# Order of value tiles, of modulation products and of head sums in a two-block transformer kernel

**Trace summary.** One profiled execution on the slowest core, in us unless ns is written; L12 is line 12 of the kernel. 1 busy time (PEld: TensorE's weight loads), 2 busy tenths in 40 slices (PEclk: granted clock), 3 DMA queues, 4 the chain that ended last, 5 costly groups with the idle time before them and its releaser, 6 DMA issues.

```text
span 2123.4 us, 23380 instructions
## 1 busy us (share of the span) xinstructions
PE 1932.5 (91%) x9286; PEld 1384.9 (65%) x9286; DVE 816.5 (38%) x1504; ACT 296.3 (14%) x712; POOL 68.0 (3%) x122
## 2 busy tenths in 40 slices
PE   8999999999999999998999999999999986666675
PEld 5586465788888885684788888886888632212221
DVE  6697696667778324128321102126122200000001
ACT  2200281210101001006200000014001100000000
POOL 1011000000000001000000000000000000000000
PEclk9999999999999999999999999999999887888888
DMA  9455303334444135320344534442365799999997
GB/s 355 168 202 184 119 1 118 111 142 182 152 159 159 55 143 112 126 92 21 102 153 151 179 128 139 150 144 74 130 234 232 294 420 422 422 422 422 422 422 303
DMA packets 86019, 422.72 MB, mean 199 GB/s; under 512 B 9840, under 2 KB 9968, under 8 KB 60912
## 3 DMA queue, kind: packets, MB, share of 16 engines
q1 hardware_dynamic: 70416, 364.10, 44.7%
q0 software_dynamic: 15520, 57.45, 7.8%
HBM read 420.47 MB, written 2.95 MB: 199 GB/s over the span
## 4 chain that ended last, share of the span: by engine, by line
PE 73%; DMA 18%; DVE 7%; issue 1%; ACT 1%; SPq 1%; DVEq 0%; ACTq 0%
PE ps L708 28%; DMA ring<-in_up 9%; PE ps L730 7%; DMA ring<-in_gate 6%; PE ps L947 6%; PE ps L843 4%; PE ps L1325 3%; PE ps L752 3%; PE ps L762 3%; PE ps L792 3%; PE ps L783 2%; PE ps L1040 2%; PE ps L1058 2%; PE ps L1082 2%; DVE small L2057 1%
## 5 line engine op out<-in xcount | busy, mean ns | idle before, releaser
L708 PE MATMUL ps<-xn,ring 128*128 128x256 f32 (+1 forms) x1376 | 308.2, 385 | 3.0 <-ACT xn L1437 1.7
L708 PEld LDWEIGHTS ps<-xn,ring 128*128 128x128 f32 x1376 | 260.5, 190 | 49.0 <-issue 10.4
L708 PE MATMUL ps<-big,ring 128*128 128x256 f32 x736 | 162.9, 384 | 11.3 <-DMA ring<-in_memkv 9.8
L1325 PE MATMUL ps<-ring,aux 128*32 128x512 f32 x616 | 110.0, 704 | 59.7 <-DMA ring<-in_up 31.0
L708 PEld LDWEIGHTS ps<-big,ring 128*128 128x128 f32 x736 | 141.1, 192 | 32.0 <-DMA ring<-in_memkv 9.8
L708 PE MATMUL ps<-aux,ring 128*128 128x257 f32 x704 | 153.4, 380 | 0.0
L708 PEld LDWEIGHTS ps<-aux,ring 128*128 128x128 f32 x704 | 133.6, 190 | 19.1 <-issue 0.4
L2335 DVE TENSOR_TENSOR work<-work,ps 128x512 f32<-128x512 f32 x8 | 8.3, 1043 | 346.9 <-PE ps L1325 346.9
L947 PE MATMUL ps<-ring,xn 128*128 128x512 f32 x256 | 114.9, 605 | 5.5 <-ACT xn L1441 4.0
L1821 DVE SCALAR_TENSOR_TENSOR aux<-aux,scond 128x1024 f32<-128x1024 f32 x84 | 103.0, 1277 | 5.5 <-DMA aux<-in_ada 5.5
L1325 PEld LDWEIGHTS ps<-ring,aux 128*32 128x32 f32 x616 | 24.0, 120 | 122.7 <-issue 122.7
(11 more groups left out here) (349 smaller groups left out, 2732.4 us busy)
## 6 DMA issues: line engine op xcount, KB each, us to landing
ring<-in_gu SPq DMA_DIRECT2D x88, 512.0 KB, 3.3
aux<-in_ada POOLq DMA_DIRECT2D x80, 512.0 KB, 4.7
ring<-in_gate SPq DMA_DIRECT2D x40, 1024.0 KB, 23.5
ring<-in_up SPq DMA_DIRECT2D x37, 1024.0 KB, 25.9
ring<-in_wqkv SPq DMA_DIRECT2D x48, 512.0 KB, 4.5
ring<-in_down SPq DMA_DIRECT2D x32, 704.0 KB, 4.1
ring<-in_win SPq DMA_DIRECT2D x44, 512.0 KB, 3.2
hT<-in_up SPq DMA_DIRECT2D x16, 1024.0 KB, 23.7
```

The source lines that it names most:

```text
L708: mm = pe.matmul(ps[:, bank(s, c), 0:T], ring[:, slot(s.u0, j), k * P:(k + 1) * P], rhs(kk), start=kk == 0, stop=kk == nk - 1)
L1325: mm = pe.matmul(ps[o:o + 32, (4, 5, 7)[part], :], lhs(k, e), srcs[e][:, a * UNIT + h * 512:a * UNIT + (h + 1) * 512], start=k == 0, stop= ...
```

**Old kernel.**

| | before |
|---|---|
| time, median of 3 runs | 2128.96 us (2123.52 to 2129.01) |
| profiled execution, its time / its span | 2126.17 us / 2123.4 us |
| TensorE (PE) busy | 1932.5 us, 91% |
| VectorE (DVE) busy | 816.5 us, 38% |
| ScalarE (ACT) busy | 296.3 us, 14% |
| chain that ended last | PE 73%, DMA 18%, DVE 7%, issue 1%, ACT 1% |
| granted TensorE clock, mean | 0.959 of full speed |

**Task.**

```python
for i in range(2):                      # x, ctx: 256 tokens x 1024 each
    sh_m, sc_m, g_m, sh_f, sc_f, g_f = split(silu(c) @ ada_w[i] + ada_b[i], 6)   # modulation, latent; same for c_ctx
    xn = rmsnorm(h, norm_mix[i]) * (1 + sc_m) + sh_m
    xc = rmsnorm(hc, norm_mix[i]) * (1 + csc_m) + csh_m
    if i == 0:
        y, yc = diff_attention(xn, xc, ...)           # q, k, v of both; each head's output: rmsnorm, then @ wo
    else:
        y, _ = neighbourhood_attention(xn, xc, ...)   # v = (xc, xn) @ wqkv[:, 2048:]
    h = h + g_m * y
    h = h + g_f * swiglu(rmsnorm(h, norm_ffn[i]) * (1 + sc_f) + sh_f)
    # i == 0 only: hc likewise
# second block: conv and latent attention, attention to a memory, 16 experts of 1024 x 1024 x 3 matrices
```

**Patch.** Four edits, none of which adds or drops an instruction of arithmetic:

- `v1` computes the context tiles 0 and 1 of both weight halves, then the latent tiles 2 and 3 of both. Its wait for the shifted latent tokens stands ahead of tile 4 of the stage, not 2. A half's four units are released after tiles 5 and 7, not 3 and 7 (`closes`).
- In the last pair of `qk0` VectorE does one modulation unit, not two, ahead of the closing addition, and two behind it.
- In `wo0h` the second modulation unit stands behind the fourth gated addition (j = 3), not the third (j = 2).
- TensorE turns the sums of the first head group one step of the attention loop sooner.

```diff
+        if self.closes:
+            if c in self.closes:
+                return "used", self.u0 + (self.closes.index(c) + 1) * us
+            return "chunk", self.k0 + c + 1 - sum(e < c for e in self.closes)
...
-Stage("v1", ("wqkv1", 16), 8, 8, "A", share=(4, 4)),
+Stage("v1", ("wqkv1", 16), 8, 8, "A", share=(4, 4), closes=(5, 7)),
...
+        v1_order = [(g, q) for tiles in ((0, 1), (2, 3)) for g in range(2) for q in tiles]
...
-            def tokens(s, lhs, ntile, after=None, inside=None):
+            def tokens(s, lhs, order, after=None, inside=None):
+                seen = -1
+                for c, (g, q) in enumerate(order):
+                    if g > seen:
+                        seen = g
+                        for j in range(4):
+                            landed(s.u0, 0, 4 * g + j)
                     s0 = slot(s.u0, 4 * g)
+                    bank_free(s, 0, c)
...
-                    if name == "da" and i == b + 2:
+                    if name == "da" and i == b + 1:
                         norm_stat("suba")
...
-                steps[2, 0] = lambda: pe.wait_ge(s_nA, NORM["n2l"]["a0"] + 8)
+                steps[4, 0] = lambda: pe.wait_ge(s_nA, NORM["n2l"]["a0"] + 8)
...
-                    mod_products(n, n + mods[m] - mods[m] // 3)
+                    first = mods[m] - mods[m] // 3 if m < 6 else 1
+                    mod_products(n, n + min(first, mods[m]))
                     dve.wait_ge(s_used, s.u0 + 2 * (m + 1))
                     plus(qk[:, c0 + 2 * m, lat], p[:, LAT:TOK], half).then_inc(s_freeD, 1)
-                    mod_products(n + mods[m] - mods[m] // 3, n + mods[m])
+                    mod_products(n + min(first, mods[m]), n + mods[m])
...
-                if j % 2 == 0:
-                    mod_products(MOD_EARLY + 8 + j // 2, MOD_EARLY + 9 + j // 2)
+                if j in (0, 3):
+                    mod_products(MOD_EARLY + 8 + j // 3, MOD_EARLY + 9 + j // 3)
```

More of the change, by code:

```diff
@@ L70, with __init__ @@
     readers = []
-    def __init__(self, name, weights, units, chunks, owner, width=UNIT, share=None, halves=0, plain=0, paired=False):
+    def __init__(self, name, weights, units, chunks, owner, width=UNIT, share=None, halves=0, plain=0, paired=False,
+                 closes=None):
         self.name, self.weights, self.units, self.chunks, self.owner, self.width = (
@@ L75, in __init__ @@
         self.share, self.halves, self.plain = share, halves, plain
+        self.closes = closes
         self.paired = paired or owner == "AD"
@@ L103, in plan @@
         Stage("down0", ("down0", 0), 12, 6, "D", WIDE, paired=True),
-        Stage("down0h", ("down0", 12), 4, 4, "D", WIDE, halves=2), Stage("v1", ("wqkv1", 16), 8, 8, "A", share=(4, 4)),
+        Stage("down0h", ("down0", 12), 4, 4, "D", WIDE, halves=2), Stage("v1", ("wqkv1", 16), 8, 8, "A", share=(4, 4), closes=(5, 7)),
         Stage("q1", ("wqkv1", 0), 8, 8, "A"), Stage("k1", ("wqkv1", 8), 8, 8, "AD"),
@@ L932, in mod_steps @@
                 return between
-            def tokens(s, lhs, ntile, after=None, inside=None):
[L937 to L940, removed]
-                    s0 = slot(s.u0, 4 * g)
[L942 to L952, removed]
+            def tokens(s, lhs, order, after=None, inside=None):
[5 more added lines that the diff above has]
+                            landed(s.u0, 0, 4 * g + j)
+                    s0 = slot(s.u0, 4 * g)
+                    bank_free(s, 0, c)
+                    for k in range(KC):
+                        if inside and (c, k) in inside:
+                            inside[c, k]()
+                        mm = pe.matmul(ps[:, bank(s, c), 0:512], lhs(k, q),
+                                       ring[:, s0:s0 + 4, k * P:(k + 1) * P], start=k == 0, stop=k == KC - 1)
+                    computed(s, c, mm)
+                    if after:
+                        after(c)
             def norm_sums(name):
@@ L1129, in first_norm @@
                 (norm_sums if c == 0 else norm_stat)("n0", *([stats2[:, 0, :]] if c else []))
-            tokens(st["memva"], lambda k, q: memG[:, k, q * P:(q + 1) * P], 2, first_norm)
-            tokens(st["memvb"], lambda k, q: memG[:, k, q * P:(q + 1) * P], 2,
+            tokens(st["memva"], lambda k, q: memG[:, k, q * P:(q + 1) * P], [(0, 0), (0, 1)], first_norm)
+            tokens(st["memvb"], lambda k, q: memG[:, k, q * P:(q + 1) * P], [(0, 0), (0, 1)],
                    inside={(1, 0): lambda: norm_bc("n0"), (1, 2): lambda: mod_rows(0), (1, 5): lambda: mod_turn(0)})
@@ L1142, in _ @@
             banks_read(st["v0"])
-            tokens(st["v0"], lambda k, q: xn[:, k, q * P:(q + 1) * P], 4, rotate_two)
+            tokens(st["v0"], lambda k, q: xn[:, k, q * P:(q + 1) * P], [(g, q) for g in range(2) for q in range(4)],
+                   rotate_two)
             all_read(st["v0"])
@@ L1161, in value_steps @@
                 steps[1, 3] = lambda: norm_stat("n2l")
-                steps[2, 0] = lambda: pe.wait_ge(s_nA, NORM["n2l"]["a0"] + 8)
+                steps[4, 0] = lambda: pe.wait_ge(s_nA, NORM["n2l"]["a0"] + 8)
                 return steps
-            tokens(st["v1"], lambda k, q: xn[:, k, q * P:(q + 1) * P], 4, lambda c: norm_bc("n2l") if c == 1 else None,
-                   value_steps())
+            tokens(st["v1"], lambda k, q: xn[:, k, q * P:(q + 1) * P], v1_order,
+                   lambda c: norm_bc("n2l") if c == 1 else None, value_steps())
             rows(st["q1"], lambda k: xn[:, k, lat], LAT)
@@ L1621, in _ @@
             to_values = lambda c: vv[:, c % 4, (c // 4) * 512:(c // 4 + 1) * 512]
-            copy_out(st["v1"], to_values, only=range(1))
+            to_values1 = lambda c: vv[:, v1_order[c][1], v1_order[c][0] * 512:(v1_order[c][0] + 1) * 512]
+            copy_out(st["v1"], to_values1, only=range(1))
             group_sums("n2l")
-            copy_out(st["v1"], to_values, only=range(1, 2))
+            copy_out(st["v1"], to_values1, only=range(1, 2))
             shift("n2l")
-            copy_out(st["v1"], to_values, only=range(2, 8))
+            copy_out(st["v1"], to_values1, only=range(2, 8))
             copy_out(st["q1"], lambda c: qk[:, c, lat], scale=0.125)
```

**Forecast.** TensorE, busy 91% of the span, was taken to set the pace; shorter waits gave 4.0 + 0.9 + 0.8 + 1.9 = 7.6 us off 2128.96 us, so 2121.4 us, between 2115.5 and 2127.5.

**Effect.** New time over old: 0.9949, so faster.

The changed kernel takes 2115.3 us (median), the kernel before 2125.48 us over its eight runs: ratio 0.9949, interval 0.994 to 0.9957. One of the eight runs of the changed kernel was in a slow state (2841.52 us at a mean granted clock of 0.667); the median counts it, the ratio leaves it out, and over the other seven runs the median is 2114.74 us. So the gain is 10.2 us by the medians and 10.8 us by the ratio, against 7.6 us forecast. The forecast started from the median of three runs, 2128.96 us; over eight runs the kernel before is 3.5 us faster than that.

The account below looks back on a forecast made before the run.

Parts of the forecast that it names:

- Value tiles: In v1, two further context tiles ahead of TensorE's 4.00 us wait for the shifted latent tokens cover it: about 4.0 us saved.
- the four waits: TensorE's waits for short VectorE or ScalarE chains at the changed places; their shrinking was claimed as the whole gain, 7.6 us.
- Closing addition of the first layer's last pair ahead of a modulation pair: End of qk0: the addition can start when TensorE's last product is done, near 183.7 not 184.59: about 0.9 us.
- Head sums turned one step sooner: First attention: sums turned ahead of some 1 us of value products, so VectorE's chain to wo0 starts sooner: about 0.8 us.
- Addition ahead of a modulation pair in the first layer's output projection: In wo0h, sums of squares wait 1.98 us for an addition behind a 2.47 us modulation pair; addition first: about 1.9 us.
- Everything later shifts with it.: After the edited places: everything later, expert loads included, hangs on this chain and should shift with it; no separate size.
- The base: Whole kernel: the starting time before the change, 2128.96 us, from which the forecast of 2121.4 us was counted down.

**Why the prediction was right about the waits and wrong about what they cost.**

The main cause of the gain is the wait in the second layer's values. Moving it two tiles later saved 4.00 us of idle TensorE time and about 3 us of matmuls at half clock behind it: the 96 instructions after it took 44.17 us with the wait and 41.20 us without. With that edit alone the kernel went from 2125.16 to 2119.19 us (ratio 0.9964); with the other three edits alone it went to 2122.07 us (0.9986); with all four, on another occasion, from 2125.48 to 2115.3 us (0.9949).

- **Value tiles: "about 4.0 us saved".** The step that failed, and with it the premise that the gain is what the four waits shrink by. The wait itself was read rightly: two more context tiles cover the wait for the shifted latent tokens, and the next stage did not wait for its weights although ring slots were released later (its first 128 instructions took 27.64 us before and after). But the term counted only the idle time in front of the matmuls and put their speed behind it at no change, without a reason. The row that the forecast read as a wait also had four instructions in 3.75 us, against sixteen in 7.11 us elsewhere: some 0.9 us each, not 0.44. That was the half clock, on the line that was quoted. Measured by the starts of the same instructions in the traces before and after, the term is 7.0 us. The Trainium skill, "TensorE: Matmul & The Clock Gate", section "HAM oscillation — how this bites in real kernels", describes this for waits on a DMA between bursts of matmuls: the next burst starts with the clock at half. The traces agree for this wait on ScalarE. In the three kernels that had its 4.00 us of idle time, the 96 matmuls after it took longer than 41.20 us: by 2.97 us in the kernel before, by 3.32 us with the values alone in their old order, and by 1.74 us with the new order and the wait alone put back. With the wait moved, or filled with eight instructions of no use, the granted clock stayed at 1.00 and they took 41.20 and 41.47 us.
- **Closing addition of the first layer's last pair ahead of a modulation pair: 0.9 us.** Right: TensorE's wait went from 1.50 to 0.56 us, and the products that moved behind it delayed nothing: the start of the values, and the first scores of the attention, came 1.59 us earlier in the changed trace alike (0.66 us of which it was already ahead before this edit).
- **Head sums turned one step sooner: 0.8 us.** Right: VectorE's wait for them went from 2.08 to 1.19 us, and the chain behind it shifted whole.
- **Addition ahead of a modulation pair in the first layer's output projection: 1.9 us.** Right in kind; 0.7 us too small in the changed trace, but not in every trace. From the first sum of squares to the next matmul of the projection it was 385.28 - 381.68 = 3.60 us and is 379.68 - 378.68 = 1.00 us. The wait of 1.98 us had split one group of 16 instructions into 14 and 2, and the last two took 0.55 us to the next matmul. With the values in their old order the step was 2.6 us as well. In the other two kernels with this edit (the value wait put back, idle or filled) it was 1.9 us, as forecast: there the group still waited twice for ScalarE, about 0.2 us each, and took 1.70 us and 1.73 us instead of 1.00 us.
- **"Everything later shifts with it."** Right on the whole. At the start of the second block's mixing stage, 1546.1 us in the kernel before, the changed trace is 11.76 us ahead, and it ends 9.7 us ahead. The 2.1 us between the two lie behind that and do not follow the change: from there to the end it took 577.3 us before and 579.4 us after in the profiled executions, and 574.2 to 575.6 us in the four kernels with parts of the change undone or altered.
- **The base.** The forecast of 2121.4 us was counted down from 2128.96 us, the median of three runs that lay between 2123.52 and 2129.01 us; over eight runs it is 2125.48 us. Of the 6.1 us between forecast and time, 3.5 us are this, and 2.6 us are missing gain. Another 25 runs of the kernel before gave 2125.16 us, so the three lay high by chance.

The traces add up to 0.9 + 0.9 + 2.6 + 7.0 = 11.4 us, and the ratio says 10.8 us (9.1 to 12.8 us). The parts measured alone agree: by their ratios the value order gave 7.7 us and the other three edits 3.0 us, 10.6 us together. The remainder is smaller than the intervals.

**What to carry to other kernels.**

A wait of TensorE costs its idle time and what the matmuls behind it lose in clock: compare the mean time of the first instructions after the wait with that of the same instructions elsewhere before sizing a term. Independent tiles put ahead of the wait got both back here; if there are none, matmuls of no use can get back the second, as they did in one trace (41.47 us for the 96 instructions, not 42.94 us). And take the base from enough runs: the median of three that differed by 5.5 us was off by 3.5 us here, a third of the gain.

**What the runs showed of the hardware that was not expected.**

The fall of the clock behind a wait of one length is not of one size: after the same 4.00 us of idle time the 96 matmuls lost 2.97 us in the kernel before, 3.32 us with the values in their old order and 1.74 us with the wait alone put back. The loss follows the time spent at the lower level. As an estimate from the mean granted clock of the stretches behind the wait (0.62 over 7.33 us, 0.70 over 10.35 us, 0.80 over 7.64 us, with two levels) that was 5.6, 6.2 and 3.1 us, and a little over half of it was lost each time. What sets its length these runs do not show. And where TensorE has short gaps at the start of an attention, the clock falls in some executions and not in others. Timeline, the third scores of the second attention, kernel before:

```profile
964.91 1.13 PE L1058 MATMUL ps<-big 64*128 64x512 f32 x4 [2.74 <-ACT work L1515]
```

and the kernel after:

```profile
952.35 1.90 PE L1065 MATMUL ps<-big 64*128 64x512 f32 x4 [2.74 <-ACT work L1523]
```

The idle time ahead is 2.74 us in both, and the same four instructions took 1.13 us at full clock and 1.90 us at a clock that was half for most of them (mean 0.56). The changed trace lost 0.8 us there, and gained 0.5 us at the start of the first attention, where the trace before had the half clock instead. Neither comes from the change. The changed kernel and three of the others (values in their old order, wait put back, wait filled) run the same instructions up to the first attention, and from 249 to 262 us their mean granted clock was 1.00, 0.61, 0.87 and 1.00. Six traces, one execution of each kernel, are too few to say how often it happens.
